# A two-layer decoder trunk on one core: the norm's factor taken behind the projection and the router, filler banks regrouped, the gather in two passes

## The diff under test

At the layer head TensorE turns raw x, chunk by chunk, so the transposes no longer wait for the factor; the gain is applied at the evacuation as before. The factor comes in behind the products, at the evacuation of each projection tile (one value for each token, on partitions). F01 and F23 have tokens along the free axis; for them the two factor columns are spread by a diagonal matrix and a product with ones (rsB), and VectorE multiplies by it. The router does the same: raw x_mid is turned, copied without gain, g2 is multiplied into the router's weights ahead of time, and the factor comes in with the bias. The four output products, the turning of chunk 0 and the router product of chunk 0 are interleaved, and some TensorE filler products ("spin") are dropped. xn is still made, for the gather alone. Gather: all 8 products of chunk 0 run first, then the 8 of chunk 1, and S of chunk 0 is signalled before S of chunk 1 is made. The first expert's window xw is evacuated straight from PSUM. Filler banks: kB and yB use bank 6, cO1 bank 2, and yB moves up one step. One load (down matrix of expert 1) no longer waits for the router product.

```diff
-           [["kB"], ["comp"], []],
-           [[], [], ["yB"]],
+           [["kB"], ["comp"], ["yB"]],
+           [[], [], []],
-FILLER_BANK = {"hid": 6, "yC1": 0, "wP01": 2, "wP10": 3, "wP11": 0}
+FILLER_BANK = {"hid": 6, "kB": 6, "yB": 6, "cO1": 2, "yC1": 0, "wP01": 2, "wP10": 3, "wP11": 0}
...
-                sp.wait_ge(*is_filled(lay, "rout"))
-                settle(sp)
                 load_expert_down(lay, 1)
...
+                def turn_tokens(prefix, c):
+                    xc = x[:, c, :].rearrange("p (q m) -> p m q", m=KM)
+                    for j in range(2):
+                        use = f"{prefix}{c}{j}"
+                        free(use)
+                        for k in range(4):
+                            m = pe.transpose(bank(use)[:, k * P:(k + 1) * P], xc[:, 4 * j + k, :], ident)
                         fill(m, use)
-                pe.wait_ge(xn_ready.sem, xn_ready.at(lay, 2))
-                turn_tokens("xT")
+                pe.wait_ge(x_loaded, 16)
+                for c in range(CH):
+                    pe.wait_ge(x_new.sem, x_new.at(lay, c - 1))
+                    settle(pe)
+                    turn_tokens("xT", c)
...
                 project_features("F01", 0)
+                pe.wait_ge(diag_ready.sem, diag_ready.at(lay, 1))
...
+                for c in range(CH):
+                    m = pe.matmul(bank("rsB")[:, c * P:(c + 1) * P], ones[:, :], diag[:, c, :], start=True, stop=True)
+                fill(m, "rsB")
                 project_features("F23", 1)
...
+                out_product(0, 0)
+                out_product(0, 1)
+                out_product(1, 0)
                 pe.wait_ge(x_mid.sem, x_mid.at(lay, 1))
-                spin(4, 0, 6)
-                pe.wait_ge(xn_ready.sem, xn_ready.at(lay, 4))
-                turn_tokens("nT")
-                spin(7, 0, 3)
...
+                turn_tokens("nT", 0)
+                out_product(1, 1)
+                pe.wait_ge(rout_scaled.sem, rout_scaled.at(lay, 1))
                 free("rout")
+                router_product(0)
+                pe.wait_ge(x_mid.sem, x_mid.at(lay, 2))
+                turn_tokens("nT", 1)
+                spin(7, 0, 2)
+                fill(router_product(1), "rout")
...
-                pe.wait_ge(S_ready.sem, S_ready.at(lay, 2))
-                for mm in range(KM):
-                    free(f"xs{mm}")
-                    for c in range(CH):
+                for c in range(CH):
+                    pe.wait_ge(S_ready.sem, S_ready.at(lay, c + 1))
+                    pe.wait_ge(xn_ready.sem, xn_ready.at(lay, c + 1))
+                    for mm in range(KM):
+                        if c == 0:
+                            free(f"xs{mm}")
                         m = pe.matmul(bank(f"xs{mm}"), xn[:, c, mm, :], S[:, c, :], start=(c == 0), stop=(c == 1))
-                    fill(m, f"xs{mm}")
-                for mm in range(KM):
-                    pe.wait_ge(*is_evacuated(lay, f"xs{mm}"))
+                        if c == 1:
+                            fill(m, f"xs{mm}")
...
-                pe.wait_ge(xw_ready.sem, xw_ready.at(lay, 1))
+                pe.wait_ge(first_xw.sem, first_xw.at(lay, KM))
+                for b in range(4):
+                    pe.wait_ge(*is_evacuated(lay, f"xs{(b + 2) % 8}"))
                 gate_up(0, gu_weights(0), range(KM)).then_inc(gu_done.sem, 1)
...
-                evac(proj[:, 0, 1682:PROJ], bank("T4c0")[:, 0:360], "T4c0")
+                evac(proj[:, 0, 1682:PROJ], bank("T4c0")[:, 0:360], "T4c0", scale=st[:, 0:1])
...
+                for c in range(CH):
+                    ins = dve.tensor_scalar(diag[:, c, :], ident, st[:, c:c + 1], None, ALU.mult)
+                ins.then_inc(diag_ready.sem, 1)
+                full("rsB")
+                release(dve.tensor_copy(rsb, bank("rsB")[:, 0:SEQ]), "rsB")
...
+                    release(dve.tensor_tensor(conv_in[:, 2 * i:2 * i + 2, 3:], bank(use).rearrange("p (k n) -> p k n", k=2),
+                                              rsb.unsqueeze(1).broadcast_to([P, 2, SEQ]), ALU.mult), use)
...
+                dve.tensor_tensor(w_rout[:, :, :], w_rout[:, :, :], bc(g2[:, :], [P, KM, NG + NE]), ALU.mult)\
+                    .then_inc(rout_scaled.sem, 1)
...
+                add_out(0, 0)
+                add_out(0, 1)
+                add_out(1, 0)
+                copy_turned(0)
+                add_out(1, 1)
+                normalise_tokens(0)
+                copy_turned(1)
+                normalise_tokens(1)
...
-                ins = dve.tensor_tensor(rl, bank("rout")[:, 0:2 * (NG + NE)].rearrange("p (c n) -> p c n", c=CH),
-                                        b_rout[:, :].unsqueeze(1).broadcast_to([P, CH, NG + NE]), ALU.add)
+                for c in range(CH):
+                    ins = dve.scalar_tensor_tensor(rl[:, c], bank("rout")[:, c * 36:(c + 1) * 36], st[:, c:c + 1], b_rout[:, :],
+                                                   ALU.mult, ALU.add)
...
                 for c in range(CH):
-                    ins = dve.tensor_scalar(tmpS[:, c], iota, st[:, 128 + 2 * c:129 + 2 * c], None, ALU.is_equal)
-                link(ins)
-                for c in range(CH):
+                    link(dve.tensor_scalar(tmpS[:, c], iota, st[:, 128 + 2 * c:129 + 2 * c], None, ALU.is_equal))
                     dve.scalar_tensor_tensor(S[:, c, :], iota, st[:, 129 + 2 * c:130 + 2 * c], tmpS[:, c], ALU.is_equal,
                                              ALU.add).then_inc(S_ready.sem, 1)
                 for mm in range(1, KM, 2):
                     full(f"xs{mm}")
+                    dve.tensor_scalar(xw[0][:, mm, :], bank(f"xs{mm}")[:, 0:WIN], g2[:, mm:mm + 1], None,
+                                      ALU.mult).then_inc(first_xw.sem, 1)
```

More of the change, by code:

```diff
@@ L138, in group_uses @@
     return uses
-BANK_USES = [(f"xT{i}", i) for i in range(4)]
+BANK_USES = [(f"xT{i // 2}{i % 2}", i) for i in range(4)]
 for _i, _n in enumerate(
[1 row of a table removed]
[1 row of a table added]
          "uq00", "uq01", "uq10", "uq11", "ukv00", "ukv01", "ukv10", "ukv11", "umT", "mB0", "mB1", "T0c1", "T1ac0",
@@ L149 @@
 BANK_USES += [("yA0", 1), ("yA1", 4), ("wo00", 5), ("wo01", 6), ("wo10", 7), ("wo11", 2)]
-BANK_USES += [(f"nT{i}", i) for i in range(4)] + [("rout", 4), ("rank", 5)]
+BANK_USES += [(f"nT{i // 2}{i % 2}", i) for i in range(4)] + [("rout", 4), ("rank", 5)]
 BANK_USES += [(f"xs{m}", (6 + m) % 8) for m in range(8)] + [("cw0", 7), ("cw1", 6)]
@@ L260, in trunk @@
         proj = carve(CH, PROJ)
+        diag = proj[:, 0, 0:CH * P].rearrange("p (c n) -> p c n", c=CH)
+        rsb = proj[:, 1, 0:SEQ]
         qT = carve(AG, SEQ)
@@ L318, in trunk @@
         cwT = carve(4, SEQ, start=S_at)
+        nT = carve(KM, SEQ, start=S_at)
         xw = [carve(KM, WIN) for _ in range(3)]
@@ L397, in trunk @@
         head_roots = {n: Signal(f"{n}_roots", 1) for n in ("mla", "nsa_q", "nsa_k", "cmp_k", "mlstm")}
-        xn_ready = Signal("xn_ready", 4)
+        xn_ready = Signal("xn_ready", 2)
+        diag_ready = Signal("diag_ready", 1)
+        rout_scaled = Signal("rout_scaled", 1)
+        first_xw = Signal("first_xw", KM)
         gains = Signal("gains", 1)
@@ L697, in _ @@
                 n[0] = 0
-                pool.wait_ge(xn_ready.sem, xn_ready.at(lay, 2))
+                pool.wait_ge(*is_filled(lay, "xT11"))
                 settle(pool)
@@ L721, in _ @@
                     pool.sem_inc(conv_done.sem, 1)
-                pool.wait_ge(xn_ready.sem, xn_ready.at(lay, 4))
+                pool.wait_ge(xn_ready.sem, xn_ready.at(lay, 2))
                 settle(pool)
@@ L804, in _ @@
                 project_features("F01", 0)
+                pe.wait_ge(diag_ready.sem, diag_ready.at(lay, 1))
+                pe.wait_ge(setup_mem, 5)
+                free("rsB")
+                settle(pe)
+                for c in range(CH):
+                    m = pe.matmul(bank("rsB")[:, c * P:(c + 1) * P], ones[:, :], diag[:, c, :], start=True, stop=True)
+                fill(m, "rsB")
                 project_features("F23", 1)
@@ L1098, in _ @@
                     pe.wait_ge(*is_evacuated(lay, use))
-                for c in range(CH):
[L1100 to L1106, removed]
-                pe.wait_ge(x_mid.sem, x_mid.at(lay, 1))
@@ L1122, in _, with out_product, router_product @@
-                fill(ins, "rout")
+                def out_product(c, half):
+                    use = f"wo{c}{half}"
+                    free(use)
+                    for m in range(3):
+                        ins = pe.matmul(bank(use), xT[:, m, c * P:(c + 1) * P], w_out_view(half)[:, m, :],
+                                        start=(m == 0), stop=(m == 2))
+                    fill(ins, use)
+                def router_product(c):
+                    for j in range(2):
+                        pe.wait_ge(*is_evacuated(lay, f"nT{c}{j}"))
+                    for m in range(KM):
```

(105 more changed lines are left out.)

20 lines of the change are left out of this document (3 added, 17 removed), and 2 rows, old and new, of the table BANK_USES.

## What the kernel has to compute

```python
def rms_norm(x, g):
    y = x * rsqrt(mean(x * x, axis=-1) + EPS)       # one factor per token
    return y * g                                     # one gain per feature

for l in range(2):                                   # SEQ 256, D_MODEL 1024, float32
    n1 = rms_norm(x, norm1_g[l])
    proj = n1 @ w_in[l]                              # 2554 columns, three head groups
    y = concat(nsa(proj), mlstm(proj), mla(proj))
    x = x + y @ w_out[l]
    n2 = rms_norm(x, norm2_g[l])
    gl = n2 @ w_group[l] + b_group[l]                # 4 groups
    el = n2 @ w_expert[l] + b_expert[l]              # 32 experts, top 1 group, top 2 in it
    x = x + combine(experts(n2))                     # gate, up, silu, down per expert
```

## Where the time went without the edit

| | us |
|---|---|
| median of 3 runs (lowest, highest) | 960.81 (959.28, 963.31) |
| the profiled execution's own time | 968.46 |
| its span | 966.6 |
| PE busy, DVE busy, ACT busy | 868.0, 294.3, 266.4 |
| x read first by ScalarE (first layer) | 10.52 |
| DMA rate over 234 to 330, 330 to 435 us | 405, 421 GB/s |
| DMA rate over 201 to 234 us | 88 GB/s |

### One profiled run, no edit

How to read it: one execution, slowest core, us unless ns; L and a number is a source line. 1 busy time by engine, 2 the same in 40 slices (tenths; PEclk the granted TensorE clock), 3 DMA queues, 4 the chain that set the end, 5 groups by cost and what they waited for, 6 DMA issues and landing times.

```text
span 966.6 us, 14760 instructions
## 1 busy us (share of the span) xinstructions
PE 868.0 (90%) x4958; PEld 506.9 (52%) x4958; DVE 294.3 (30%) x833; ACT 266.4 (28%) x702; POOL 75.4 (8%) x79
## 2 busy tenths in 40 slices
PE   4999989898999988887799998998999998888777
PEld 2755776574555543444474576656455554444333
DVE  2037754344111111112204777434411111111102
ACT  3134353212222222212203436221222222222110
POOL 1090000022000000000008000002200000000000
PEclk9999969989999999999899998999999999999979
DMA  8892302453999999996329320236399999999531
GB/s 248 257 289 92 132 1 88 179 213 131 405 421 420 420 422 420 421 421 224 139 87 269 117 99 34 87 136 256 122 389 420 420 421 421 421 420 421 239 135 43
DMA packets 65769, 248.94 MB, mean 258 GB/s; under 512 B 22553, under 2 KB 26361, under 8 KB 40356
## 3 DMA queue, kind: packets, MB, share of 16 engines
q1 hardware_dynamic: 64700, 244.81, 64.6%
q0 software_dynamic: 432, 1.59, 0.6%
q10 hardware_dynamic: 568, 1.65, 0.5%
HBM read 246.97 MB, written 2.63 MB: 258 GB/s over the span
## 4 chain that ended last, share of the span: by engine, by line
PE 68%; DMA 19%; DVE 6%; ACT 2%; issue 2%; SPq 2%; ACTq 0%; DVEq 0%
DMA ring<-in_moe_w_up 18%; PE PS L1149 17%; PE PS L785 12%; PE PS L1159 7%; PE PS L1019 4%; PE PS L798 3%; PE PS L1268 3%; PE PS L1139 3%; PE PS L1075 3%; PE PS L1104 2%; PE PS L1165 2%; PE PS L1049 1%; SPq L594 1%; PE PS L1154 1%; PE PS L772 1%
## 5 line engine op out<-in xcount | busy, mean ns | idle before, releaser
L1149 PE MATMUL PS<-ring,arena 128*64 128x256 f32 x1344 | 176.2, 406 | 31.3 <-DMA ring<-in_moe_w_up 23.7
L1149 PEld LDWEIGHTS PS<-ring,arena 128*64 128x64 f32 x1344 | 92.7, 140 | 114.5 <-DMA ring<-in_moe_w_up 40.1
L2130 DVE COPY arena<-PS 128x512 f32 x66 | 45.7, 692 | 280.5 <-PE PS L1165 280.5
L785 PE MATMUL PS<-ring,arena 128*128 128x512 f32 (+2 forms) x320 | 112.5, 508 | 2.1 <-ACT arena L1288 2.1
L785 PEld LDWEIGHTS PS<-ring,arena 128*128 128x128 f32 x320 | 56.0, 189 | 52.7 <-issue 42.8
L1159 PE MATMUL PS<-ring,arena 128*64 128x512 f32 x336 | 79.4, 593 | 1.8 <-ACT arena L1511 1.8
L1508 ACT ACTIVATE arena<-PS 128x128 f32<-128x128 f32 x66 | 18.3, 278 | 162.6 <-PE PS L1149 162.6
L1288 ACT ACTIVATE arena<-PS 128x512 f32<-128x512 f32 (+7 forms) x62 | 32.2, 530 | 106.5 <-PE PS L798 35.0
L1149 PE MATMUL PS<-arena 128*64 128x256 f32 x384 | 49.4, 397 | 7.4 <-DMA arena<-in_moe_w_up 7.4
L2127 DVE TENSOR_TENSOR arena<-arena,PS 128x128 f32<-128x128 f32 x66 | 19.0, 288 | 119.9 <-ACT arena L1508 119.6
L1511 ACT ACTIVATE arena<-PS 128x128 f32<-128x128 f32 x66 | 18.3, 277 | 127.3 <-PE PS L1154 127.3
(11 more groups left out here) (314 smaller groups left out, 1026.0 us busy)
## 6 DMA issues: line engine op xcount, KB each, us to landing
ring<-in_moe_w_gate SPq DMA_DIRECT2D x42, 1024.0 KB, 16.9
ring<-in_moe_w_up SPq DMA_DIRECT2D x42, 1024.0 KB, 18.9
ring<-in_moe_w_down SPq DMA_DIRECT2D x42, 1024.0 KB, 16.2
arena<-in_moe_w_down SPq DMA_DIRECT2D x24, 1024.0 KB, 18.7
ring<-in_w_in SPq DMA_DIRECT2D x6, 2048.0 KB, 9.6
keep<-in_moe_w_gate SPq DMA_DIRECT2D x12, 1024.0 KB, 17.5
keep<-in_moe_w_up SPq DMA_DIRECT2D x12, 1024.0 KB, 19.5
arena<-in_moe_w_gate SPq DMA_DIRECT2D x12, 1024.0 KB, 21.2
```

The lines of the kernel that those rows point to most:

```text
L785: ins = pe.matmul(bank(use)[:, at0:at0 + b - a], xT[:, m, c * P:(c + 1) * P], w[:, m, a - o:b - o], start=(m == 0), stop=(m == KM - 1))
L1149: ins = pe.matmul(PS[k * WIN:(k + 1) * WIN, u % 3, 0:FE], xw[u % 3][:, m, :], w[:, :, m, k:FE:2], start=(m == 0), stop=(m == KM - 1))
L2130: return dve.tensor_copy(ysT[:, :, bass.ds(o, WIN)].rearrange("p (k j) n -> p k j n", k=2), PS[:, 7, :].rearrange("p (j k n) -> p k j n", ...
```

## Expected

From about 241 us to each expert loop's end the weight stream binds; ahead of it is a serial chain. Savings of 5.2 + 3.3 - 0.6 + 5.3 + 4.3 + 2.6 + 1.0 = 21.1 us give 940 us, range 932 to 948.

## Measured

Run time went down by 2.9%.

| | before | changed |
|---|---|---|
| median (lowest, highest), us | 960.89 (959.28, 963.31) | 933.51 (932.90, 935.65) |
| ratio, 95% interval | | 0.9711 (0.9663 to 0.9760) |
| profiled execution: time, span, granted clock | 968.46, 966.6, 0.965 | 934.02, 931.9, 0.986 |

A forecast was written before the change was run, and what follows sets the result against it.

The forecast's parts named there:

- the chains that were forecast at 21.1 us: Savings ahead of the weight stream, at heads, router, gather and expert 0's start, less the rsB product: 21.1 us in all.
- the filler banks I count as nothing, with 1 us either way: New PSUM banks and steps for kB, yB and cO1: no gain claimed, 1 us either way.
- in the second layer, turning raw x ahead of the norm's factor saves 5.2 us: Second layer's head, last add to F01: of 8.3 us only one turn and one evacuation remain, about 3.1; 5.2 saved.
- The product that spreads the factor: At both layer heads, the added rsB product costs 0.3 us a layer, 0.6 in the sum.
- the same in the first layer saves 3.3 us: First layer's head: F01 started at 19.98 us, chunk 1's raw turn would end near 14.8; 3.3 us counted as saved.
- the router saves 5.3 and 4.3 us: Output product to router bias: 22.9 us becomes 17.6 with chunk 0 under the output product; 5.3 and 4.3 us saved.
- the one-hot S of the first 128 tokens is ready 1.3 us early, 2.6 us in all: Gather: the first S is ready 1.3 us before the second, so the 14.0 us gather starts earlier, twice: 2.6 us.
- reading the first expert's input straight from PSUM gives 0.5 us a layer of its 2.3 us: After the gather: gate_up 0 comes 2.3 us earlier, mostly lost behind VectorE's job table; 0.5 us a layer, 1.0 in all.
- The danger named, half clock through the gather because spins are gone: Both gathers at 1.2 GHz take 28 us instead of 14, time near 968 us; slower by over 0.5% given 0.02.

## Afterwards

### Why the prediction was right in its total and wrong in its parts

The forecast was 940 us, 20.9 us faster, range 932 to 948; measured were 933.5 us, 27.4 us faster. The total fell within the range, but its largest single term was absent. That it fell there is in part luck: the chains that were forecast at 21.1 us gave about 17, and a term counted as nothing gave about 9.

**The main cause.** Two things make up the 27.4 us. About 9 us are TensorE's clock in the attention: before, TensorE waited 2.7 us for one evacuation in the attention of each layer, and its clock stood at 1.2 GHz for about 16 us behind it in the first layer, and for some 14 us of the attention, in three spells, in the second. With that wait merely filled by five useless products, and all else as before, no half clock was left in either attention and the kernel took 950.7 us (9.4 us less); with the new filler plan alone (the PSUM banks and steps given to the small pieces of work between the attention groups) it took 951.8 us (9.1 us less). The other 17 us (950.7 to 933.5) are shorter chains, read from the traces of the kernel with the filled wait and of the changed one, which had nearly the same clock (0.989 and 0.986) and spans of 948.1 and 931.9 us: 11.2 us from output product to gather, 4.6 us from the combination to the second layer's first projection, and small terms of both signs. (The two parts fall 0.9 us short of 27.4, as the kernel before was timed anew beside each.)

The parts do not simply add. Taken out of the changed kernel one at a time, the filler plan costs 15.3 us, the router 15.4 and the head 7.2, 37.9 us in all. In the traces of the last two about 4 us each are half clock in the first attention, which these edits do not touch. Why the filler plan is worth 15.3 us there and 9.1 us in the kernel before was not found.

**Step: "the filler banks I count as nothing, with 1 us either way". Wrong.** This is the step that failed. Alone the filler plan is worth 9.1 us, and put back in the changed kernel it costs 15.3 us (948.8 us). I looked for removed waits, and those are small: at full clock the first attention takes 65.4 us with the old plan and its wait filled, and 63.8 us with the new plan. What I did not read was the granted clock of that stretch in the profile that I had, where one slice of 40 stood at 6 and the twelve instructions behind the wait took 2.66 us instead of 1.45. The slower work behind a wait cost twice what the wait did (6.1 us against 2.7 us in the first layer). The Trainium skill, page "TensorE: Matmul & The Clock Gate", section "Why this matters for your kernels", asks for idle gaps between bursts of products to be kept short, so that the clock doesn't drop in mid-kernel. The traces agree with that, with 0.50 behind the 2.7 us wait and 1.00 where it was filled; but the gaps that brought a drop here, of 2.7 and of 1.9 us, are shorter than the page's row warns of.

**Step: in the second layer, turning raw x ahead of the norm's factor saves 5.2 us. Right for that chain.** The last add to the first projection went from 8.34 to 2.82 us, 5.5 us. The product that spreads the factor, forecast at 0.3 us a layer, took 0.45. The layer kept less of it: from the third projection to the last it took 72.5 us instead of 70.7, since 3.4 us of it ran at half clock. With the old head put back the stage was 70.7 again, but the same 1.8 us also stand in the first layer of the kernel that had only the filler plan changed, with the old head. So it is a spell of the clock, and that the new head causes it is not shown. With the old head put back alone the kernel took 940.7 us, 7.2 us more, of which 3.9 us in its trace are half clock in the first attention.

**Step: the same in the first layer saves 3.3 us. Wrong in effect.** The first projection started 3.9 us earlier, but the third then waited 1.6 us for its weights, which landed at 34.5 us and let it start 1.7 us earlier than before. Their load is issued at 17.4 us behind twenty small loads, whatever TensorE does. The kernel before reached this stage at 36.2 us only because its first projections started slowly: two or three instructions a us until 25 us, where later ones started four or five. In the trace with the filled wait they were fast from their start at 20 us, and the old head reached the stage at 34.2 us. So the raw turn is worth 1.7 us there where the first products are slow, and nothing where they are fast.

**Step: the router saves 5.3 and 4.3 us. Right.** Raw tokens are turned and multiplied under the output product, and the factor comes in with the bias. Output product to bias went from 22.9 to 16.9 us and from 21.8 to 16.9 us, so 6.0 and 4.9. With the old router put back in the changed kernel the stage up to the gather grew by 4.7 us in each layer, and the kernel took 949.0 us. These 15.4 us are more than the 9.4 us of the stage: 4.3 of them are the clock of the first attention in that trace, and 1.7 a spell of half clock in the first layer's projections.

**Step: the one-hot S of the first 128 tokens is ready 1.3 us early, 2.6 us in all. Oversized.** From the first comparison for S to the first gather product it went from 2.69 to 2.14 us, 0.55 a layer. I had taken the second comparison at 0.82 us, the mean of two that took 0.98 and 0.74; in the changed kernel the first tokens' took 1.14. GpSimd worked beside all of these, so that alone does not explain it, and the cause is open. And the earlier S was not fully used: it was ready 1.67 us after the first comparison began, but TensorE was still in ten products of no use (the "spins" ahead of the gather), and the gather started when these ended, at 2.14 us. The gather in two passes was not run alone.

**Step: reading the first expert's input straight from PSUM gives 0.5 us a layer of its 2.3 us. Right in the first layer.** The first expert's products now start 0.8 us after the gather instead of 2.6, but start of gather to the first down load went from 27.4 to 26.8 us (28.8 to 26.8 in the second layer): the job table on VectorE still ends 8.2 us after the gather, ahead of the first expert's work there.

**The danger named, half clock through the gather because spins are gone, did not come.** In the changed kernel's trace both gathers ran at a clock of 1.00 and took 13.9 us. The clock was the right thing to look at, but for another place and the other sign.

### What to carry to other kernels

Before pricing a change in waits, read the granted clock of the stretch behind each wait of TensorE: a wait of 2.7 us cost 6 us more in slow work, and was off the list because it was short. A wait that can't be removed can be filled with products of no use, but counted in instructions: ten float32 products were twenty instructions and 4.6 us, which gave most of the gain back, and five, in 2.4 us, kept it. And when a stage starts earlier, look at what else it needs: the first layer's head won 3.9 us and handed 1.6 of them to a load whose issue does not depend on it.

### What the hardware showed that I had not expected

- The half clock outlasts its cause. Behind an idle 2.7 us TensorE was busy without a gap from 128 us on, and its clock stayed at 0.50 until about 144.
- The same code does not always fall. Four kernels share the attention of the changed kernel, with a wait of 1.9 us in each layer. In the first layer the clock stayed at 1.00 behind it in two of them (the changed kernel and the one with the new filler plan alone) and fell to 0.50 for 10 us in the others (old router, old head). In the second layer it stayed at 1.00 in the changed kernel and with the old router, and fell for 3.4 us in the other two. Over 30 timed runs of the kernel before, time and mean granted clock go together (correlation -0.86; 0.985 in the fastest, 954.8 us, and 0.965 in the slowest, 968.1 us). The Trainium skill, page "TensorE: Matmul & The Clock Gate", section "What's actually happening", says that the length of the slow start differs from run to run of one kernel. The traces agree: the kernel before and the one with the filled wait are the same up to the attention, and their first 64 instructions of the projections took 16.4 and 14.1 us. Where else in a kernel runs differ, one trace of each can't show.
- Short spells of half clock also came with TensorE fully busy, with no wait before them. In the changed kernel:

```profile
514.00:515.00 1.00, 1.00 (x6) 0.61 (x5) 0.76 (x2) 0.00 (x0) 0.00 (x0) 1.00 0.00 0
...
516.00:517.00 1.00, 1.00 (x2) 0.46 (x2) 0.73 (x2) 1.00 (x4) 0.00 (x0) 0.50 0.00 0
...
520.00:521.00 1.00, 1.00 (x4) 0.46 (x3) 0.93 (x3) 0.00 (x0) 0.00 (x0) 1.00 0.00 0
```

  What sets them off was not found. This one began 1 us after eight instructions that read only 4 partitions each; the spell in the first layer's projections of the kernel with the new filler plan alone, at 76 us, began 1.4 us after the same ones. Whether they set it off was not tried.
- The column of the granted clock says nothing of the start. In the kernel before it reads 1.00 from 20 to 36 us, but from 20 to 24 TensorE started two or three instructions of 256 columns a us, and from 26 on four or five. There the rate of the instructions is the witness.
